# Later scalings and turns of the second half, a later reload of the residual, and another order of the last tiles in a one-layer decoder step

### Which function is being tuned?

```
h = rmsnorm(x, norm_mix);  p = h @ w_in
x = x + concat(GLA heads(p), HGRN2 heads(p)) @ w_o      # the mixer, two groups of 4 heads
h = rmsnorm(x, norm_ffn)
x = x + (silu(h @ w1) * (h @ w3)) @ w2                  # D_FF = 2816
y = rmsnorm(x, norm_final)
```

### What does the change do?

It does three things.

- The five scalings of the second half (four tiles and the sample) move from behind steps 27 (two tiles), 29 (two tiles) and 31 (sample) to behind steps 29, 30, 31, 32 (a tile each) and 33 (sample). The turns move from steps 34, 46, 58, 70 to 38, 49, 60, 71, and all that hangs on them moves along; the sample's turn moves from behind step 33 to behind step 37.
- The reload of the residual, the sample's rows and the final norm's weights, with the waits ahead of it, moves in SP's program from before `load_w2(4)` to behind `load_w2(8)`.
- In the last round the sample comes ahead of tiles 2 and 3 instead of between them: in PE's order, in DVE's additions and final norms, in ACT's squares and in SP's stores. `FINAL` lists the order; the sample is entry `SAMPLE` = 6 instead of 7.

```diff
-Y_ORDER = [[0, 1, 2, 3], [0, 1, 2, 3], [0, 1, 2, 3, 4], [0, 1, 2, 4, 3]]
+Y_ORDER = [[0, 1, 2, 3], [0, 1, 2, 3], [0, 1, 2, 3, 4], [0, 1, 4, 2, 3]]
+
+FINAL = [(0, 0), (0, 1), (0, 2), (0, 3), (1, 0), (1, 1), (1, 4), (1, 2), (1, 3)]
+SAMPLE = 6
...
-        TURN_AT = [34, 46, 58, 70]
+        TURN_AT = [38, 49, 60, 71]
...
-            sp.wait_ge(prod_pe[1], 14 * GROUPS)
-            sp.wait_ge(xp_st, 48)
-            sp.dma_start(x2[:], xd[0:4].rearrange("t p d -> p t d")).then_inc(x2_ld[0], 16)
-            sp.dma_start(x_res[0:NS, 8, :], xd[8, 0:NS]).then_inc(x2_ld[1], 16)
-            sp.wait_ge(g_st[1], 16 * GROUPS)
-            sp.dma_start(nf, norm_final.partition_broadcast(P)).then_inc(nf_ld, 16)
+
+            def load_residual():
+
+                sp.wait_ge(prod_pe[1], 14 * GROUPS)
+                sp.wait_ge(xp_st, 48)
+                sp.dma_start(x2[:], xd[0:4].rearrange("t p d -> p t d")).then_inc(x2_ld[0], 16)
+                sp.dma_start(x_res[0:NS, 8, :], xd[8, 0:NS]).then_inc(x2_ld[1], 16)
+                sp.wait_ge(g_st[1], 16 * GROUPS)
+                sp.dma_start(nf, norm_final.partition_broadcast(P)).then_inc(nf_ld, 16)
...
             for v in range(4, W2_UNITS):
                 load_w2(v)
+                if v == 8:
+                    load_residual()
                 if v + 2 < W2_ROUND:
                     load_hidden(0, v + 2)
...
             for n in range(4, 8):
-                if n == 7:
+                if n == SAMPLE:
                     y_upper(3)
...
-                if at == 27:
+                if at == 29:
                     dve.wait_ge(xp_st, 48)
-                    scale(3, 0, 0, 2)
-                if at == 29:
-                    scale(3, 0, 2, 4)
-                if at == 31:
+                if 29 <= at < 33:
+                    scale(3, 0, at - 29, at - 28)
+                if at == 33:
                     scale(3, 1)
...
             final_norm(4)
+            add_y(3, 4)
+            final_norm(5)
             add_y(3, 2)
-            final_norm(5)
-            add_y(3, 4)
             final_norm(6)
             add_y(3, 3)
             final_norm(7)
```

More of the change, by code:

```diff
@@ L744, in _ @@
                 load_hidden(0, v + 2)
-            sp.wait_ge(prod_pe[1], 14 * GROUPS)
-            sp.wait_ge(xp_st, 48)
-            sp.dma_start(x2[:], xd[0:4].rearrange("t p d -> p t d")).then_inc(x2_ld[0], 16)
-            sp.dma_start(x_res[0:NS, 8, :], xd[8, 0:NS]).then_inc(x2_ld[1], 16)
-            sp.wait_ge(g_st[1], 16 * GROUPS)
-            sp.dma_start(nf, norm_final.partition_broadcast(P)).then_inc(nf_ld, 16)
+            def load_residual():
[5 more added lines that the diff above has]
+                sp.dma_start(nf, norm_final.partition_broadcast(P)).then_inc(nf_ld, 16)
             def store_y(n):
-                h, t = divmod(n, 4) if n < 7 else (1, 11 - n)
+                h, t = FINAL[n]
                 sp.wait_ge(yf_done, n + 1)
-                if n == 7:
+                if n == SAMPLE:
                     sp.dma_start(y_sample, x_res[0:NS, 8, :]).then_inc(out_st, 16)
@@ L1542, in y_tile @@
             def y_tile(n):
-                return x_res[0:NS, 8, :] if n == 7 else x2[:, n % 4 if n < 7 else 3, :]
+                return x_res[0:NS, 8, :] if n == SAMPLE else x2[:, FINAL[n][1], :]
             def final_root(n):
-                rows = NS if n == 7 else P
+                rows = NS if n == SAMPLE else P
                 inverse_root(ms[0:rows, n:n + 1], rs[0:rows, n:n + 1], lnms_done, groups_before(N_STAGES) + n + 1, rs_done)
             def final_square(n):
-                r, t = (1, n) if n < 4 else (3, n - 4 if n < 7 else 4)
-                rows = NS if n == 7 else P
+                r, t = 2 * FINAL[n][0] + 1, FINAL[n][1]
+                rows = NS if n == SAMPLE else P
                 act.wait_ge(y_dve, y_done(r, t))
@@ L2293, in final_norm @@
                 dve.wait_ge(rs_done, groups_before(N_STAGES) + n + 1)
-                rows = NS if n == 7 else P
+                rows = NS if n == SAMPLE else P
                 for a, b in ([(0, D)] if n < 8 else [(0, 512), (512, D)]):
-                    x = x_res[0:NS, 8, a:b] if n == 7 else x2[:, n % 4 if n < 7 else 3, a:b]
+                    x = x_res[0:NS, 8, a:b] if n == SAMPLE else x2[:, FINAL[n][1], a:b]
                     nc.vector.scalar_tensor_tensor(out=x, in0=x, scalar=rs[0:rows, n:n + 1], in1=nf[0:rows, a:b],
```

### Where does the old version spend its time?

The page is one execution under the profiler, slowest core; times in us unless marked ns, Lnnn a source line. Parts: engine busy times, 40 slices in busy tenths (PEclk is TensorE's granted clock), DMA queues, the critical chain, the costliest instruction groups (busy, mean ns, idle before and its releaser), DMA issues.

```text
span 1335.3 us, 23054 instructions
## 1 busy us (share of the span) xinstructions
PE 1305.6 (98%) x9464; PEld 1187.4 (89%) x9464; DVE 745.5 (56%) x1081; ACT 603.2 (45%) x978; POOL 62.0 (5%) x105
## 2 busy tenths in 40 slices
PE   7999999999999999999999999999999999999997
PEld 6997899898887788999999999999999978888886
DVE  5333675755225776688797544555787743462223
ACT  5224545632226556457665344333555542452112
POOL 0000321000000320000000000000000000000000
PEclk9999999999999999999999999999999999999999
DMA  5622201533212115225223202122333494655221
GB/s 191 158 76 86 95 33 33 175 126 128 94 67 95 67 62 188 90 82 198 100 100 118 96 34 96 65 97 72 113 129 114 140 332 138 198 178 210 66 77 71
DMA packets 49228, 153.18 MB, mean 115 GB/s; under 512 B 3792, under 2 KB 17392, under 8 KB 40176
## 3 DMA queue, kind: packets, MB, share of 16 engines
q1 hardware_dynamic: 49136, 151.88, 33.0%
HBM read 126.90 MB, written 24.71 MB: 114 GB/s over the span
## 4 chain that ended last, share of the span: by engine, by line
PE 82%; DVE 8%; ACT 3%; DMA 3%; issue 3%; SPq 0%; DVEq 0%; ACTq 0%
PE ps L2346 24%; PE ps L2348 24%; PE ps L2347 24%; DMA raw<-in_wstream_g 1%; PE ps L2700 1%; PE ps L2353 1%; PE ps L2696 1%; PE ps L2583 1%; PE ps L2354 1%; PE ps L2683 1%; PE ps L2673 1%; DVE wb_b L1716 1%; DMA raw<-in_wstream_a 1%; PE ps L2661 1%; DVE x_res L1702 1%
## 5 line engine op out<-in xcount | busy, mean ns | idle before, releaser
L2346 PE MATMUL ps<-h_hi,whi 128*128 128x320 f32 (+2 forms) x464 | 155.2, 334 | 0.5 <-DVE h_lo L1654 0.5
L2346 PE MATMUL ps<-f_hi,wb_a 128*128 128x256 f32 (+1 forms) x528 | 152.6, 289 | 2.6 <-ACT ps L1406 2.6
L2346 PE MATMUL ps<-f_hi,wb_b 128*128 128x256 f32 (+1 forms) x528 | 153.3, 290 | 1.1 <-DVE wb_a L1716 0.7
L2348 PE MATMUL ps<-f_hi,wb_b 128*128 128x256 f32 (+1 forms) x528 | 153.1, 290 | 0.0
L2347 PE MATMUL ps<-f_lo,wb_b 128*128 128x256 f32 (+1 forms) x528 | 152.9, 290 | 0.0
L2348 PE MATMUL ps<-h_hi,wlo 128*128 128x320 f32 (+2 forms) x464 | 152.7, 329 | 0.0
L2348 PE MATMUL ps<-f_hi,wb_a 128*128 128x256 f32 (+1 forms) x528 | 152.6, 289 | 0.0
L2347 PE MATMUL ps<-h_lo,whi 128*128 128x320 f32 (+2 forms) x464 | 152.6, 329 | 0.0
L2347 PE MATMUL ps<-f_lo,wb_a 128*128 128x256 f32 (+1 forms) x528 | 152.4, 289 | 0.0
L2346 PEld LDWEIGHTS ps<-f_hi,wb_a 128*128 128x128 f32 x528 | 100.0, 189 | 3.2 <-DVE wb_b L1720 1.8
L2346 PEld LDWEIGHTS ps<-f_hi,wb_b 128*128 128x128 f32 x528 | 100.5, 190 | 1.8 <-DVE wb_a L1716 0.8
(11 more groups left out here) (428 smaller groups left out, 3095.1 us busy)
## 6 DMA issues: line engine op xcount, KB each, us to landing
raw<-in_wstream_g SPq DMA_DIRECT2D x44, 512.0 KB, 4.7
raw<-in_wstream_a SPq DMA_DIRECT2D x19, 1024.0 KB, 4.8
raw<-in_wstream_f SPq DMA_DIRECT2D x17, 1024.0 KB, 5.8
x_res<-in_wstream_f SPq DMA_DIRECT2D x17, 1024.0 KB, 4.8
raw<-in_wstream_b SPq DMA_DIRECT2D x16, 1024.0 KB, 4.8
gated_hidden<-x_res SPq DMA_DIRECT2D x11, 576.0 KB, 3.4
x_res<-gated_hidden SPq DMA_DIRECT2D x11, 576.0 KB, 4.2
x_res<-in_x_prompt SPq DMA_DIRECT2D x12, 512.0 KB, 7.0
```

Source lines behind the costliest of these rows:

```text
L2346: nc.tensor.matmul(out, a_hi, b_hi, start=first, stop=False, skip_group_check=goes_on)
L2348: return nc.tensor.matmul(out, a_lo, b_hi, start=False, stop=last, skip_group_check=goes_on)
```

### What were the times without the change?

| | |
|---|---|
| median of 3 runs | 1340.45 us (1339.89 to 1341.0) |
| the profiled execution | 1337.09 us |
| its span from the first to the last instruction | 1335.3 us |
| mean granted clock of TensorE | 0.995 |
| PE busy | 1305.6 us (98%), 9464 matmuls |
| DVE busy | 745.5 us (56%) |
| ACT busy | 603.2 us (45%) |
| transfers | 153.18 MB, mean 115 GB/s |

### Faster or slower?

The kernel now needs 0.70% less time.

| | before | after |
|---|---|---|
| first timing, median | 1340.46 us (4 runs) | 1329.29 us (4 runs, 1328.08 to 1329.68) |
| its ratio | | 0.9930, interval 0.9908 to 0.9951 |
| second timing (e1_all below) | 1337.51 us (26 runs) | 1329.05 us (6 runs) |
| its ratio | | 0.9943, interval 0.9930 to 0.9956 |
| profiled execution, span | 1335.3 us | 1327.9 us |

The kernel became faster, by 7.6 us in the second timing (5.9 to 9.4 by its interval). By that timing's ratio, 0.9930 of the 1340.45 us that the forecast started from, it would be 1331.1 us, inside the range.

The account below looks back on a forecast made before the run. PE, busy 98% of the span, was taken as the bound, so only its stops and the tail could be won: 2.2 + 4.2 + 0.2 = 6.6 us off the median 1340.45 gives 1333.8 us, range 1330.5 to 1337.5.

Parts of the forecast that it names:

- The starting point: Whole kernel: the 6.6 us gain was taken from the timed median 1340.45 us, not the profiled execution's 1337.09 us.
- The lead, 2.2 us: Scalings and turns: VectorE sheds 3.15 us of idle time, less 0.9 us for last low parts one step later.
- A: Rival in the lead: VectorE takes nothing back, so 5.0 us are won there; 1331.0 us in all, 12%.
- gaps of 1.49 and 1.66 us: VectorE's idle times in the lead, before 639.72 and 645.40, while it waited for PE; claimed to go.
- Rival B: Lead: the third pair's stop lowers the clock, nothing absorbs it, only 0.4 us won there; 1335.7 us, 19%.
- The third pair's stop: PE's expected stop of 1.6 to 3.2 us behind the third pair of turns, moved to steps 60, 61.
- The sample's turn: Lead, behind product 37: scaling ends by 638.9, some 0.3 us earlier possible; PE stops about 1 us or slightly less.
- The reload, 4.2 us: At w2 unit 4: moving the residual's reload behind unit 8 removes the stop and slow clock; gain 4.2 us.
- Rival C: Reload: the wait only moves to hidden tile 10 or unit 9, as costly as at unit 4; 1338.0 us, 6%.
- The cover: Time by which data behind the moved reload (unit 9, tile 10, unit 10) precede PE's need: some 9 us.
- The tail, 0.2 us: After the last matmul: the last tile's addition no longer waits behind a norm; gain 0.2 us, bounds -0.2 and +0.6.
- Rival D: Lead: VectorE stops PE at every turn pair, four stops of 5.0 us with slow clock; 1348.5 us, 4%.

Follow-up runs that it names:

- e1_all: The changed kernel with all three parts, run again beside the kernel before; ratio 0.9943, median 1329.05 us, lead 92.91 us.
- e2: The kernel before with only the lead's part, the moved scalings and turns; ratio 0.9975, lead 92.59 us.
- e5: The changed kernel with the last pair of turns at step 70 instead of 71; ratio 0.9921, lead 91.82 us.
- e7: The changed kernel with the third pair of turns at 58 and the last at 70; ratio 0.9940, lead 91.96 us.
- e10: The changed kernel with only VectorE's order changed, the lead's work ahead of the gate block's low part; ratio 0.9934, lead 91.00 us.
- e8: The changed kernel with the residual's reload behind w2 unit 4 instead of unit 8; ratio 0.9953, lead 92.97 us.
- e11: The changed kernel with turns at 41, 48, 55, 69 and VectorE's order unchanged; ratio 0.9934, lead 93.09 us.
- e4: The kernel before with only the tail's part, the sample ahead of the last two tiles; ratio 0.9991, end 6.91 us.
- e9: The changed kernel with turns at 41, 48, 55, 69 and the lead's work ahead in VectorE's order; ratio 0.9935, lead 89.77 us.
- e6: The changed kernel with the third pair of turns at 58 instead of 60; ratio 0.9935, lead 92.99 us.

### Why was the prediction right and wrong?

- **The starting point: wrong, by most of the miss.** The step that failed is "the stops are the same work in each, so I take the 6.6 from the median". The stops are the same work, but what a stop costs is not, since the clock behind it differs from run to run; the clock also falls in some runs and not in others in stages that the change leaves alone; and the median was that of three runs at the upper end of what was measured later. From the 26 runs' 1337.5 the same 6.6 gives 1330.9, too high by 1.6 us and no longer by 4.5. From the profiled execution it gave 1330.5, which the text had and left aside.
- **The lead, 2.2 us: mechanism right, size a little low.** 2.15 and 2.47 against the profiled before (e1; after and e2), as reckoned from VectorE's idle time: over the stretch it sat idle for 13.67 us before and 10.01 after (95.06 - 81.39 and 92.59 - 82.58), 3.7 less where 3.15 were reckoned, and had 1.2 more to do before the lead's end where 0.9 were reckoned. e5, e7, e10 and VectorE's equal shift in e1, e2 and e8 support that its work and idle time set the end, and A (nothing taken back) is out. The gaps of 1.49 and 1.66 us are gone and that of 1.50 stayed. But the earlier trace rows are one run of before, and the one with the shortest slow clock of three: against the mean of the three (95.93) the four new leads (mean 92.77) gain 3.2.
- **Rival B: its premise came true and its price was wrong.** The third pair's stop lowered the clock in four profiles of five. "Nothing absorbs it" was the error: e1, e2 and e8 ended the lead 0 to 0.4 us later than the run without it, since PE has to wait for VectorE's chain anyway. In e11, where PE's own products were that chain, a slow clock was not hidden.
- **The sample's turn: right.** The scaling ended at 637.27 + 0.74 = 638.0, where 638.9 less some 0.3 was reckoned, in a run 0.4 us ahead from the start; PE stopped for 0.6 us for a copy and not for the scaling. The 0.75 us at the lead's end and the 2.4 us at the third pair were foreseen (1 us; 1.6 to 3.2).
- **The reload, 4.2 us: right for that run, too high as a mean.** Unit 4 gave back 4.0 by the table. Where the clock stays up behind the old stop it is 2.3 to 2.4, so the mean over the three is 2.9. Rival C is out. The cover was put at some 9 us; unit 10 has 9.7 (1116.3 - 1106.6), but unit 9 only 1110.87 - 1105.40 = 5.5. The forecast let what stands behind the reload land with the residual's own delay of 12.1 us, though in its rows the first unit behind it was split 15.6 us after the issue; so it was with tile 10, and the tile's split and the unit's own came on top.
- **The tail, 0.2 us: right in sign, 0.5 in size.** 0.3 in the chain and 0.2 in the landing of the last stores. By the estimate from the Trainium skill's page "DMA: Bandwidth & Descriptors" (Anatomy of one DMA — SWDGE (gpsimd) path) it would have been a loss of 0.4; e4 alone, at 6.91 against 7.43, speaks against it here.
- **Rival D: out.** No lead here came near four long stops.

The means, 3.2 + 2.9 + 0.5 = 6.6 us, happen to be the forecast's sum, through two errors of opposite sign, and stand 1.0 below the timed 7.6, within its interval.

### What carries over to other kernels?

Take the gain from the same run that its stops were read in, and read the place in more than one profile before giving its price, if a clock may fall there: part of the price is then a chance. A stop on the busiest engine costs little or nothing, slow clock included, where that engine would wait for another anyway (e1, e2, e8), and was not hidden where its own work was the chain (e11): look for who has no idle time from the place to the next meeting point. Before two profiles are set against each other, look whether the clock fell in only one of them. And idle time of such an engine in a fixed chain can be filled by putting independent work ahead of the waiting instruction in its program; here that gave back less than the work moved (e10: 1.6 to 2.0 of 2.5 us).

### What did the runs show of the hardware?

- A stop of one length may lower TensorE's clock or leave it, in one program at one place: 2.39 us lowered it in e1 and left it in after (and lowered it in e2, e5 and e8, where the lead has the same third pair). At unit 4 a stop of 2.33 us lowered it in before, 2.66 in e2 and 2.21 in e4 left it. 1.84 us lowered it in e11 and left it in e9; e11 had stopped for 1.18 and 0.27 us shortly before, e9 for 0.45. The Trainium skill, "TensorE: Matmul & The Clock Gate" (Part 1: The HAM clock gate), says that the window in which the activity is watched is free-running and does not start anew with the kernel; these rows agree with that, but none shows its phase.
- The scatter between runs of one kernel goes with the mean granted clock: of the 26 runs of before those at 0.996 took 1335.5 to 1335.7 us, those at 0.993 1338.2 to 1340.7. Part of it arises ahead of all that the change touches: the four profiles in which the clock did not fall between 200 us and product 28 (e1, e7, e10, e11) reach that product at 620.7 to 621.2, the nine in which it fell once, near 280 or 305 us, at 622.2 to 624.8, and e6, where it fell twice, at 625.0.
- The first hidden tile or unit behind the 2 MB reload, with 768 KB more between, is split 14.0 us behind the reload's issue in e8 and 15.4 to 16.3 in the other thirteen profiles, wherever the reload stands among the units.
